# Attention's product with the values: the values as the array's weights, in two alternating column halves

## The edit

In `pe_weigh` the operands change places: the values of one key tile (128 keys x 64) become the weights, and the turned weights (128 keys x 128 queries) move. The output of a key tile lies on PSUM partitions 0 to 63 for even key tiles and on 64 to 127 for odd ones, each half a sum of its own, and 128 columns wide per query tile, so bank 6 holds four query tiles. After four query tiles ScalarE (`na`, `mla`) or VectorE (`diff`) copies the bank to SBUF. `pe_fold` then multiplies each 128 x 128 block of it, as weights, with `fold`, two identity matrices of 64 x 64 one above the other: this adds the halves and turns the result to 128 queries x 64, into bank 7. `dve_finish` works on four query tiles at a time, from bank 7. The constant `fold` is loaded at the start; `minus_half` becomes one broadcast column to make room.

```diff
-        minus_half, trig = sb("minus_half", 4.75, [P, P]), sb("trig", 5.25, [P, 2, NT, HROPE])
+        minus_half, fold = sb("minus_half", 5.1875, [P, 1]), sb("fold", 4.75, [P, HV])
+        trig = sb("trig", 5.25, [P, 2, NT, HROPE])
+        o_places = {n: sb(f"o_{n}", kb, [P, HALF]) for n, kb in (("na", W0 + 22), ("diff", A0 + 64), ("mla", A0 + 35))}
...
+            sp.e.dma_start(fold[:, :], A["fold"]).then_inc(*consts_in.done("fold"))
...
-            pool.e.tensor_tensor(out, out, minus_half[:, 0:out.shape[-1]], ALU.pow).then_inc(*pool_done(of, *key))
+            pool.e.tensor_tensor(out, out, minus_half[:, 0:1].to_broadcast([P, out.shape[-1]]), ALU.pow).then_inc(*pool_done(of, *key))
...
         def pe_weigh(l, i):
+
             kind, hd, q, _, _ = step(i)
             t0, n = PLAN[q][0:2] if kind == "na" else (0, NT)
             v = {"na": v_na, "diff": v_diff, "mla": v_mla}[kind]
-            if q == 0:
+            if q == 0 and kind == "mla":
+                pe.wait_ge(*v_scaled.by(l, NT - 1))
+            if q % 4 == 0:
                 claim(6)
-                if kind == "mla":
-                    pe.wait_ge(*v_scaled.by(l, NT - 1))
             pe.wait_ge(*copied(l, i))
             for j in range(n):
-                last = mm(ps[:, 6, q * HV:(q + 1) * HV], turned_weights(i)[:, j * P:(j + 1) * P],
-                          v[:, t0 + j, hd * HV:(hd + 1) * HV], j == 0, j == n - 1)
+                last = mm(ps[64 * (j % 2):64 * (j % 2) + HV, 6, (q % 4) * P:(q % 4 + 1) * P],
+                          v[:, t0 + j, hd * HV:(hd + 1) * HV], turned_weights(i)[:, j * P:(j + 1) * P], j < 2, j >= n - 2)
             last.then_inc(*weighed.done(l, i))
-            if q == NT - 1:
-                bank_free[6] = o_moved.by(l, i // NT)
-
-
-        def dve_finish(l, H):
+            if q % 4 == 3:
+                bank_free[6] = out_copied(l, i // NT, q // 4)
+
+
+        def out_place(H):
+            return o_places[HEADS[H][0]]
+
+        def out_copied(l, H, n):
+            return (o_dve if HEADS[H][0] == "diff" else o_act).by(l, H, n)
+
+        def out_copy_waits(e, l, H, n):
+
+            e.wait_ge(*weighed.by(l, NT * H + 4 * n + 3))
+            if n or H:
+                e.wait_ge(*folded.by(l, H if n else H - 1, 1 - n))
+
+        def act_out_copy(l, H, n):
+            out_copy_waits(act, l, H, n)
+            fn(out_place(H)[:, :], ps[:, 6, :], ACT.Copy).then_inc(*o_act.done(l, H, n))
+
+        def dve_out_copy(l, H, n):
+            out_copy_waits(dve, l, H, n)
+            dve.e.tensor_copy(out_place(H)[:, :], ps[:, 6, :]).then_inc(*o_dve.done(l, H, n))
+
+        def pe_fold(l, H, n):
+            claim(7)
+            if (H, n) == (0, 0):
+                pe.wait_ge(*consts_in.by("all"))
+            pe.wait_ge(*out_copied(l, H, n))
+            for c in range(4):
+                last = mm(ps[:, 7, c * HV:(c + 1) * HV], out_place(H)[:, c * P:(c + 1) * P], fold[:, :])
+            last.then_inc(*folded.done(l, H, n))
+            bank_free[7] = o_moved.by(l, H, n)
+
+
+        def dve_finish(l, H, n):
             kind, hd = HEADS[H]
-            half = hd % 2
-            out, src = ot[:, half, :, :], ps[:, 6, :].rearrange("p (t d) -> p t d", d=HV)
+            half, four = hd % 2, slice(4 * n, 4 * n + 4)
+            out, src = ot[:, half, four, :], ps[:, 7, 0:4 * HV].rearrange("p (t d) -> p t d", d=HV)
             if H >= 2:
                 dve.wait_ge(*gated.by(l, H - 2))
-            dve.wait_ge(*weighed.by(l, NT * H + NT - 1))
+            dve.wait_ge(*folded.by(l, H, n))
             if kind == "diff":
-                dve.e.tensor_copy(out, src).then_inc(*o_moved.done(l, H))
+                dve.e.tensor_copy(out, src).then_inc(*o_moved.done(l, H, n))
                 return
             dve.wait_ge(*inverted.by(l, "head", H))
-            tt(out, src, rs[:, half, :, 0:1].to_broadcast([P, NT, HV]), ALU.mult).then_inc(*o_moved.done(l, H))
+            tt(out, src, rs[:, half, four, 0:1].to_broadcast([P, 4, HV]), ALU.mult).then_inc(*o_moved.done(l, H, n))
 
         def dve_head_inverse(l, H):
             half = HEADS[H][1] % 2
...
-            for i in range(N_STEP + 3):
+            for i in range(N_STEP + 5):
                 if i < N_STEP:
                     pe_scores(l, i, (0,))
+                if i % 4 == 0 and i >= NT:
+                    pe_fold(l, i // NT - 1, i % NT // 4)
                 if kind_of(i - 2):
                     pe_turns(l, i - 2)
                 if kind_of(i) == "diff":
@@ -1359,10 +1397,19 @@
                 if kind_of(i - 3):
                     pe_weigh(l, i - 3)
 
+        def out_of_four(i):
+
+            if i % 4 != 3 or i < NT - 1:
+                return None
+            return (i // NT, 0) if i % NT == 7 else (i // NT - 1, 1)
+
         def act_attention(l):
             beside = beside_steps(l, act_na_side, act_diff_side, act_mla_side, act_group, nothing, nothing, act_tile)
-            for i in range(N_STEP):
-                act_weights(l, i, (0,))
+            for i in range(N_STEP + 4):
+                if out_of_four(i) and HEADS[out_of_four(i)[0]][0] != "diff":
+                    act_out_copy(l, *out_of_four(i))
+                if i < N_STEP:
+                    act_weights(l, i, (0,))
                 if act_copies(i - 2):
                     act_copy(l, i - 2)
                 if kind_of(i) == "diff":
@@ -1371,21 +1418,23 @@
 
         def dve_attention(l):
             beside = beside_steps(l, dve_na_side, nothing, dve_mla_side, nothing, dve_group, dve_v_mla, dve_tile, 1)
-            for i in range(N_STEP + 4):
+            for i in range(N_STEP + 5):
                 H = i // NT - 1
-                if i % NT == 3 and H >= 0:
-                    dve_finish(l, H)
+                if out_of_four(i) and HEADS[out_of_four(i)[0]][0] == "diff":
+                    dve_out_copy(l, *out_of_four(i))
                 if kind_of(i - 1) == "diff":
                     dve_inverse(l, i - 1)
                 if i < N_STEP:
                     dve_maxima(l, i)
+                if i % 4 == 0 and H >= 0:
+                    if i % NT == 0 and HEADS[H][0] != "diff":
+                        dve_head_inverse(l, H)
+                    dve_finish(l, H, i % NT // 4)
                 if kind_of(i - 1) == "diff":
                     dve_mix(l, i - 1)
                 if kind_of(i - 2) and not act_copies(i - 2):
                     dve_copy(l, i - 2)
-                if i % NT == 2 and H >= 0 and HEADS[H][0] != "diff":
-                    dve_head_inverse(l, H)
-                if i % NT == 5 and HEADS[H][0] == "diff":
+                if i % NT == 6 and H >= 0 and HEADS[H][0] == "diff":
                     dve_finish_sum(l, H)
                 next(beside, None)
...
+    return {"fold": np.tile(np.eye(HV, dtype=np.float32), (P // HV, 1)), "gla_mask": gla_mask, "ident": np.eye(P, dtype=np.float32), "trig": trig}
```

More of the change, by code:

```diff
@@ L195, in build @@
         o_moved, o_pool, o_summed, gated = steps("o_moved"), steps("o_pool"), steps("o_summed"), steps("gated")
+        o_act, o_dve, folded = steps("o_act"), steps("o_dve"), steps("folded")
         g_turned, g_hi_done, g_parted, added = steps("g_turned"), steps("g_hi_done"), steps("g_parted"), steps("added")
@@ L264, in build @@
         m_ssq, m_t = sb("m_ssq", SM, [P, NT, 2 * GROUP]), sb("m_t", SM + 0.1875, [P, NT, 2 * GROUP])
-        m_sq, m_sk, m_sp = (sb(f"m_{n}", SM + 0.375 + 0.09375 * j, [P, NT, GROUP]) for j, n in enumerate(("sq", "sk", "sp")))
+        m_sq, m_sk, m_sp = (sb(f"m_{n}", kb, [P, NT, GROUP]) for n, kb in (("sq", SM + 0.375), ("sk", 5.0), ("sp", 5.09375)))
         g3 = [sb(n, kb, [P, DT, S], F32R) for n, kb in (("g_hi", H0), ("g_lo", H0 + 32))]
@@ L1074, in pool_finish_square @@
             out = ot[:, HEADS[H][1] % 2, :, :]
-            pool.wait_ge(*o_moved.by(l, H))
+            pool.wait_ge(*o_moved.by(l, H, 1))
             pool.wait_ge(*pool_now[0])
@@ L2655, in _constants @@
     gla_mask = ((key // GLA_C == query // GLA_C) & (key <= query)).astype(np.float32)
-    return {"gla_mask": gla_mask, "ident": np.eye(P, dtype=np.float32), "trig": trig}
+    return {"fold": np.tile(np.eye(HV, dtype=np.float32), (P // HV, 1)), "gla_mask": gla_mask, "ident": np.eye(P, dtype=np.float32), "trig": trig}
 def _slices(w):
```

## The computation

```python
# mla: all keys                        # na: 8 rows x 16 columns around the query, with a bias
p = softmax(q @ k.T * scale)           # p = softmax(q @ k_near.T * scale + bias)
o = p @ v                              # o = p @ v_near
# diff: two score maps per head
a = softmax(q0 @ k0.T * scale) - lam * softmax(q1 @ k1.T * scale)
o = rms_norm(a @ v, subln_g) * (1 - lam_init)
# all heads
y = concat(o_mla * silu(g_mla), o_na * silu(g_na), o_diff * silu(g_diff)) @ w_out
x = x + gate * y
```

## Baseline

| | |
|---|---|
| time, median of 3 runs | 3295.47 us (3295.36 to 3298.41) |
| the profiled execution | 3298.65 us, span 3296.9 us |
| granted clock of TensorE, mean | 0.956 |
| TensorE (PE) busy | 3098.6 us (94%), 16,496 matmul instructions |
| weight loads (PEld) busy | 2590.3 us (79%) |
| VectorE (DVE) busy | 1736.0 us (53%) |
| ScalarE (ACT) busy | 1145.7 us (35%) |
| GpSimd (POOL) busy | 388.1 us (12%) |
| chain that ended last | PE 79%, DVE 9%, ACT 8%, issue 2% |

### Its profile

How to read it: one execution, slowest core, us unless ns; L and a number is a source line. 1 busy time by engine, 2 the same in 40 slices (tenths; PEclk the granted TensorE clock), 3 DMA queues, 4 the chain that set the end, 5 groups by cost and what they waited for, 6 DMA issues and landing times.

```text
span 3296.9 us, 39618 instructions
## 1 busy us (share of the span) xinstructions
PE 3098.6 (94%) x16496; PEld 2590.3 (79%) x16496; DVE 1736.0 (53%) x2555; ACT 1145.7 (35%) x2003; POOL 388.1 (12%) x330
## 2 busy tenths in 40 slices
PE   5999999899998999998999997999988999999996
PEld 3998877788976988877798875776666888887885
DVE  7124367767665133577757535998644233333344
ACT  2222467653313112557653313133322111112232
POOL 0042023420000160025310000000000000000000
PEclk8999999999999999998999998998689999999998
DMA  5111100000242111100000221010022111112112
GB/s 228 47 45 48 51 30 1 1 1 14 98 160 72 50 47 39 51 20 1 1 14 3 80 78 41 30 47 22 1 109 65 52 51 45 50 46 83 49 45 74
DMA packets 50706, 163.85 MB, mean 50 GB/s; under 512 B 8272, under 2 KB 11872, under 8 KB 48480
## 3 DMA queue, kind: packets, MB, share of 16 engines
q1 hardware_dynamic: 50528, 161.33, 14.5%
HBM read 144.53 MB, written 16.78 MB: 49 GB/s over the span
## 4 chain that ended last, share of the span: by engine, by line
PE 79%; DVE 9%; ACT 8%; issue 2%; DMA 1%; POOL 1%; SPq 0%; DVEq 0%; ACTq 0%; POOLq 0%
PE ps L357 73%; PE ps L372 6%; ACT e L375 3%; DVE at_nm L941 2%; ACT pt L375 1%; DMA wa<-ada 1%; DVE acc_mod L384 1%; DVE x L384 0%; DVE na_s L934 0%; ACT na_k L375 0%; DMA w_raw<-w_out 0%; ACT stk L375 0%; DVE na_q L384 0%; DVE na_kl L384 0%; DVE g_lo L378 0%
## 5 line engine op out<-in xcount | busy, mean ns | idle before, releaser
L375 ACT ACTIVATE w_hi<-w_raw 128x1024 fp32r<-128x1024 f32 (+3 forms) x155 | 150.5, 971 | 847.5 <-PE ps L357 817.8
L378 DVE TENSOR_TENSOR w_lo<-w_raw,w_hi 128x1024 fp32r<-128x1024 f32 (+3 forms) x155 | 176.4, 1139 | 434.4 <-ACT w_hi L375 434.2
L375 ACT ACTIVATE e<-ps,at_nm 128x1024 f32<-128x1024 f32 x224 | 249.5, 1114 | 353.2 <-DVE at_nm L941 332.3
L357 PE MATMUL ps<-h_hi,w_hi 128*128 128x512 f32 x1040 | 329.2, 398 | 45.4 <-DVE h_lo L378 23.2
L357 PE MATMUL ps<-w_hi,h_hi 128*128 128x512 f32 (+3 forms) x1024 | 356.8, 348 | 2.5 <-ACT lat_sq L375 1.7
L357 PE MATMUL ps<-w_lo,h_hi 128*128 128x512 f32 (+3 forms) x1024 | 354.1, 346 | 0.0
L357 PE MATMUL ps<-w_hi,h_lo 128*128 128x512 f32 (+3 forms) x1024 | 354.0, 346 | 0.0
L941 DVE TENSOR_REDUCE at_nm<-ps 128x1 f32<-128x1024 f32 x224 | 268.4, 1216 | 133.7 <-PE ps L357 132.7
L357 PE MATMUL ps<-h_lo,w_hi 128*128 128x512 f32 x1040 | 323.3, 392 | 0.0
L357 PE MATMUL ps<-h_hi,w_lo 128*128 128x512 f32 x1040 | 322.6, 391 | 0.0
L357 PE MATMUL ps<-stk,stk 96*128 96x512 f32 x832 | 255.0, 425 | 20.9 <-ACT stk L375 14.2
(11 more groups left out here) (352 smaller groups left out, 5217.2 us busy)
## 6 DMA issues: line engine op xcount, KB each, us to landing
wa<-ada SPq DMA_DIRECT2D x16, 1536.0 KB, 7.3
w_raw<-w_up SPq DMA_DIRECT2D x44, 512.0 KB, 3.5
w_raw<-w_out SPq DMA_DIRECT2D x24, 512.0 KB, 4.3
x_all<-x SPq DMA_DIRECT2D x24, 512.0 KB, 2.9
wd<-w_down SPq DMA_DIRECT2D x44, 256.0 KB, 2.6
na_bias<-na_bias SPq DMA_DIRECT2D x12, 768.0 KB, 4.2
x<-xT SPq DMA_DIRECT2D x16, 512.0 KB, 7.9
w_raw<-w_g SPq DMA_DIRECT2D x16, 512.0 KB, 3.5
```

Of the source, the lines that this page charges most:

```text
L357: return pe.e.matmul(out, lhsT, rhs, start=start, stop=stop)
L375: return act.e.activation(out, in_, func, **kw)
L378: return dve.e.tensor_tensor(out, a, b, op)
```

## Timing with the edit

The edit cost 2.3% of the run time.

The changed kernel takes 3372.77 us (median of 4 runs, 3365.83 to 3380.61), against 3295.65 us before: a ratio of 1.0228, 95% interval 1.0213 to 1.0242. It is slower by 77 us, and the profiled execution shows a span of 3365.9 us, 69 us more.

The account below looks back on a forecast made before the run. TensorE was taken to bind the latent heads and nearly the neighbourhood heads; 44 + 15 us saved there, less about 4 us in the differential heads and some microseconds of bank sharing, gave net 53 us: 3242 us (3195 to 3310).

Parts of the forecast that it names:

- the two halves overlap: In the product with the values, successive key tiles use different array halves and overlap, at about 75 ns an instruction.
- The fear on the other side: The halves don't overlap: each product instruction costs up to 60 ns more, with the fold about 3,430 us; slower had 0.25.
- the sharing of bank 7: The fold shares a PSUM bank with the side work, put at some microseconds more.
- the sum: Savings of 44 + 15 us after folds, less about 4 us in differential heads and some microseconds: net about 53 us.
- the product's gain of 67 and 38 us: Cheaper product instructions, 44 ns less each, save 67 us in the latent heads and 38 us in the neighbourhood heads.
- the fold costs 23 us in each of two groups: 16 added instructions per head, 1.9 us, cost 23 us each in the latent and the neighbourhood heads.

## Looking back

### Why the kernel became slower where a gain was forecast

The kernel takes 3372.77 us against 3295.65, where 3242 was predicted. The main cause: after every four query tiles a block of sums now passes from PSUM bank 6 over a copy to the fold in bank 7, and TensorE stops at both banks. With the fold's products moved out of bank 7 (their result thrown away) and the copy set ahead of the side evictions the kernel took 3301.45 us, 1 us more than the kernel before beside it: 76 of the 77 us lost are back (71 as the plain difference to 3372.77). No run shows a kernel with the real output and without these waits.

- **That the two halves overlap** was right. An instruction costs 68 ns in the latent heads where the prediction put 75, and with all key tiles in one half it costs 123. The fear on the other side, that they run one after another, did not come true, and its time was mis-sized as well: without overlap an instruction of 128 moving columns costs 123 ns, where the prediction had drawn a line between 64 and 192 columns and read 180. Nor do its terms add up to the 3,430 us it named: 60 ns on 2,400 instructions are 144 us and the folds 46, which makes about 3,490.
- **That the sharing of bank 7 costs "some microseconds"** is the step that failed. The hand-overs at banks 6 and 7 cost about 76 us, and the wait at bank 6 for the copy had no term in the sum at all. With the fold out of bank 7 alone 51 us came back; the differential heads lost 5.0 us instead of 41.1, for in the changed kernel the fold waits there for ScalarE's side eviction and the next side work for VectorE's finish. With the copy set earlier alone nothing came back (3384.20 us): in the neighbourhood heads the wait moved from bank 6 to bank 7. Only both edits together free the neighbourhood heads (+14.3 us against before, instead of +43.1). The prediction counted what each engine does and not where in the fixed orders of ScalarE and VectorE the release of a bank stands.
- **That the product's gain of 67 and 38 us comes in full** failed too. With both edits and no fold at all the kernel took 3256.13 us, a gain of 44 us in all on the kernel before beside it. In a latent step the 16 instructions take 1.09 us instead of 1.90, but the step falls from 4.48 to 3.92 us only: the sum has no term for the change to the halved array and back, which costs about 0.3 us a step. (With all key tiles in one half a quiet latent step takes 4.82 us, with weights of 128 columns in the whole array 4.49, and the 16 instructions 1.96 and 1.95.) Over the 192 steps of these two groups 0.33 us make some 60 us, an estimate and the larger part of what is missing: the two groups won 27 us where 105 were forecast. In a neighbourhood step of four key tiles it is most of the 0.34 us that eight instructions save (1.00 to 0.66 us, shown below); these heads gained nothing (+0.9 us), the latent heads won 28.3 and the differential heads 10.3. And not every latent step is bound by TensorE: one of 5.62 us stayed at 5.61, and there TensorE now waits 2.16 us for VectorE.
- **That the fold costs 23 us in each of two groups** came out near by luck. All 64 folds cost 45 us against 46 in the sum, but the price of one was too high (0.7 us instead of 0.95), and the differential heads, which the sum left out, paid 13 us of them; the two groups that it counted paid 13 and 12 us instead of 23 each, and 7 us lie outside these heads' steps.
- **The sum** as measured: 44 us won by the product, 45 lost by the fold, about 76 lost by the hand-overs. These are differences between one run and the next, so together they make the 77 us.

The granted clock goes with the waits. In layer 0 its mean fell from 0.98 to 0.92 in the neighbourhood heads and from 0.95 to 0.89 in the differential heads, and with both edits it was 0.94 and 0.92 (in the latent heads 1.00 before and after, 0.98 with both edits). In a neighbourhood step after an idle time of 1.75 us eight instructions of the product took 1.07 us instead of 0.66, at the lower of the two levels, 1.2 GHz (granted clock 0.55 from 466.6 to 468 us, where they lie, and 0.50 right after). Most of the loss is idle time all the same: of the 31.6 us that the two edits give back in the attention of layer 0, 24.5 are time in which TensorE was not busy and 7.1 a shorter busy time of the same instructions. The ends of matmuls are modelled, so this split is rough, and that the 7.1 us are all clock is not shown.

A quiet step of the kernel before and of the kernel after, in the latent heads, shows the part that works, and the price of the change between whole and halved array (timelines):

```profile
832.82 1.90 PE L357 MATMUL ps<-v_mla,pt 128*128 128x64 f32 x16
...
834.50 1.22 PEld L357 LDWEIGHTS ps<-stk,stk 96*128 96x128 f32 x6
834.52 1.63 PE L357 MATMUL ps<-stk,stk 96*128 96x512 f32 x6
```

```profile
787.65 0.85 PEld L360 LDWEIGHTS ps<-pt,v_mla 128*64 128x64 f32 x16 [0.18 <-issue]
787.65 1.09 PE L360 MATMUL ps<-pt,v_mla 128*64 128x128 f32 x16
...
788.68 1.23 PEld L360 LDWEIGHTS ps<-stk,stk 96*128 96x128 f32 x6 [0.17 <-issue]
```

Before, the loads run on without a gap at the borders of the product. After, the loader idles for 0.18 us ahead of the product's first load and for 0.17 us ahead of the scores'; with 128-column weights in the whole array it idles at neither place. The Trainium skill, "TensorEngine Tiling (Array Packing)", section "Tiling Modes", says that tiles take weight loads and matmuls in parallel and that a change of the tiling mode drains TensorE. The traces agree with both: 1.09 us with both halves in turn against 1.96 with one half for the same 16 instructions, and 0.33 us a step for the two changes of mode.

The same product in a neighbourhood step of four key tiles, before and after:

```profile
448.31 1.00 PE L357 MATMUL ps<-v_na,na_pt 128*128 128x64 f32 x8
```

```profile
459.59 0.66 PE L360 MATMUL ps<-na_pt,v_na 128*64 128x128 f32 x8
```

### What to carry to other kernels

An engine that is made faster in the middle of a software pipeline is worth what its next hand-over lets through: ahead of a change that sends a result through one more PSUM bank, look up where in each evicting engine's order the release of that bank stands, and who else claims it. Two column halves of TensorE made a product with 64 output columns cheaper here (68 ns an instruction instead of 119), but each excursion into the halved array cost about 0.33 us: the latent heads, with runs of 16 instructions, gained 28.3 us once waits and folds were out, the neighbourhood heads, with runs of 8 or 10, nothing. An edit that removes one of two waits in series can show nothing by itself; test them together before a cause is dropped.

### What the hardware showed that was not expected

With whole weights of 128 x 128 in fp32, an instruction of this product costs about the same with 64 moving columns (119 ns, the kernel before) as with 128 (122 ns, two heads' values as weights), and with 128 moving columns the same with 64 columns of weights in one half of the array as with 128 (123 and 122 ns). So neither the longer moving operand nor the smaller weight load changes the price alone; the overlap of the halves is all of the gain. The overlap is nearly full: 16 instructions in 1.09 us instead of 1.96, 1.8 times as fast. The price of going over to the halved array and back, 0.33 us a step in the latent heads, is about the time of three of the old instructions.
